# Low parts of the weight sums move from GpSimd to VectorE, rstd moves to PSUM, ScalarE rounds the up weights ahead: one Trainium2 core

## The chip, the cores and the metric

One program runs on one core of a Trainium2 chip. Its engines are TensorE (PE: matrix products into PSUM), VectorE (DVE), ScalarE (ACT), GpSimd (POOL) and SyncE (SP, which only issues the loads of weights). The metric is the device time of one execution in microseconds (us); the median of three executions counts. Times below that are larger than the span of a stage are offsets from the start of the profiled execution.

## The reference, cut to what matters

Two layers work on 576 tokens (512 of a prompt, 64 of a running stream) with 1024 features. Layer 0 mixes tokens with a state-space mixer, layer 1 with a gated MLP; each layer ends with the same channel mixer, and only that part is touched here:

```python
def sq_relu_ffn(x, w1, w2):                      # w1 1024 x 4096, w2 4096 x 1024
    return jnp.square(jax.nn.relu(x @ w1)) @ w2

x = layer_norm(DN_ALPHA * x + mix, ln1_g[i], ln1_b[i])
x = layer_norm(DN_ALPHA * x + sq_relu_ffn(x, ffn_w1[i], ffn_w2[i]), ln2_g[i], ln2_b[i])
```

All inputs and outputs are fp32.

## The kernel before, in words

**Units.** Weights arrive as units of 128 x 1024: the eight 128 x 128 tiles of one column of outputs. A ring of four slots holds them (`wraw`); SyncE loads unit u when TensorE has finished unit u-4. Features lie on the partitions, and the 576 tokens are two halves of 288.

**High and low parts.** Every fp32 product is three products of rounded numbers: high x high, high x low, low x high. So each unit needs a rounded copy `wh` and a low part `wl = wraw - wh` (written over `wraw`). In the channel mixer GpSimd makes both of an up unit: `split` (L624 to L627) waits for the load, rounds (L625) and subtracts (L627, one operation of 1024 columns).

**Order of the channel mixer** (`FFN_STEPS`). The 4096 hidden features are four chunks c of eight tiles. An up step (c, i) makes two tiles with two units (48 products each); eight up units are a chunk. A down step c has eight units and adds the chunk's part to the 1024 outputs. The order is: the up steps of chunk 0 and (1,0), then down 0; (1,1) to (1,3) and (2,0), then down 1; (2,1) to (2,3) and (3,0), then down 2; (3,1) to (3,3), then down 3. So five up steps (ten units) come ahead of down 0, and four ahead of downs 1 and 2. Down 3 isn't changed.

**An up unit after TensorE.** The layer norm ahead of the mixer is deferred: `xh`, `xl` hold the rows before it, and its mean and deviation come in afterwards. ScalarE copies two columns to `cd` (L1519); VectorE makes mean*c - product out of PSUM (L2219, `normalized`, which also frees TensorE's bank: `slot_evac`), then multiplies by `rstd` (L2222); ScalarE takes Relu (L1521), squares to `hq` (L1524) and rounds to `hid_h` (L1530). For chunks 0 to 2 VectorE makes the four sums of the step (`hidden_sums`, L2241 to L2245) and the low parts (L2233), ScalarE rounds the sums (L1535). `residual_tile` (L2227, L2230) normalizes one of the eight residual tiles with `rstd` and `mr`, and ScalarE scales it (L1541, `normed_residual`); this is done in the five up steps ahead of down 0, and down 0's first addition waits for all eight (`rn_ready`).

**A down pair.** Downs 0 to 2 work on two units a, b at a time (p = 0 to 3) with seven products of 2 x 2 blocks in place of eight (a Winograd form), so there are weight sums. `weight_sums` on VectorE makes s1 (L2274), s2 (L2277), the difference over b's lower half (L2278) and s4 (L2282), for the next pair while TensorE works on this one; the first pair's are made in the up step (c+1, 0). ScalarE rounds (`weight_sums_hi`, L1550 to L1558). GpSimd makes seven low parts of 512 columns (`split_sums`, L644): a lower, s1, b lower, s2, a upper, s4, b upper. TensorE (`sum_products`, L816) runs 84 products in four phases of 24, 24, 24 and 12:

```python
pe.wait_ge(m.slot_evac[s0], slot_turn(u))        # phase 1
pe.wait_ge(m.slot_evac[s1], slot_turn(u + 1))    # phase 2
pe.wait_ge(S.st_acc, 3 * q + 1)                  # phase 3
pe.wait_ge(S.st_acc, 3 * q + 2)                  # phase 4
```

beside waits for the low parts that each phase reads. VectorE's `down_pair` adds the results: D1 (L2294) after phase 1, then s1, s2 and the difference of the next pair; D2 (L2299) after phase 2, then s4 and D3 (L2303 or L2305); in down 2 four additions more (L2309 to L2314, the folds); D4 (L2318) after phase 3, which frees slot s0 for the next pair's phase 1; D5 (L2320) after phase 4, which frees s1. Behind pair 0 and pair 1 VectorE also makes the hidden sums and low parts of step (c+1, 0).

What the engines do, in which order, is written out by hand for each engine; semaphores join them.

Of the kernel before, what the change touches and what calls it, by code (L numbers as in the profile page):

```python
# [617 lines left out]
def pool_program(pool, m, A):  # L618
# [20 lines left out]
    def split_sums(q, u):  # L639

        a, b = u % RING, (u + 1) % RING

# [4 lines left out]
        pool.wait_ge(S.ws_sum, 4 * q + 3)
        low(m.wl[:, a, 0:HALF], m.wraw[:, a, 0:HALF], m.wh[:, a, 0:HALF]).then_inc(S.ws_lo, 1)
        n = weight_sum(q, 0)
        pool.wait_ge(S.ws_hi, 4 * q + 1)  # L650
        low(m.sum_l[n][:, :], m.sum_s[n][:, :], m.sum_h[n][:, :]).then_inc(S.ws_lo, 1)
        pool.wait_ge(S.ws_hi, 4 * q + 2)
        low(m.wl[:, b, 0:HALF], m.wraw[:, b, 0:HALF], m.wh[:, b, 0:HALF]).then_inc(S.ws_lo, 1)
        n = weight_sum(q, 1)
        pool.wait_ge(S.ws_sum, 4 * q + 4)
        pool.wait_ge(S.ws_hi, 4 * q + 3)
        low(m.sum_l[n][:, :], m.sum_s[n][:, :], m.sum_h[n][:, :]).then_inc(S.ws_lo, 1)
        low(m.wl[:, a, HALF:UNIT], m.wraw[:, a, HALF:UNIT], m.wh[:, a, HALF:UNIT]).then_inc(S.w_ready, 1)
        n = weight_sum(q, 2)
        pool.wait_ge(S.ws_hi, 4 * q + 4)  # L660
        low(m.sum_l[n][:, :], m.sum_s[n][:, :], m.sum_h[n][:, :]).then_inc(S.ws_lo, 1)
        pool.wait_ge(S.w_hi, u + 2)
        low(m.wl[:, b, HALF:UNIT], m.wraw[:, b, HALF:UNIT], m.wh[:, b, HALF:UNIT]).then_inc(S.w_ready, 1)
# [77 lines left out]
def tensor_program(pe, m, A):  # L741
# [63 lines left out]
    def sum_products(layer, c, p, u0):  # L805
# [36 lines left out]
        pe.wait_ge(S.ws_lo, 5 * q + 5)  # L842
# [1798 lines left out]
```

## Time and profile before

| | |
|---|---|
| median of 3 executions | 1734.19 us (1731.69 to 1735.16) |
| the profiled execution | 1734.18 us, its span 1732.5 us |
| mean granted TensorE clock | 0.985 |
| busy: PE / DVE / ACT / POOL | 1652.2 / 1214.6 / 636.7 / 784.4 us |
| first up unit of layer 0's mixer to its third down (end) | 519.7 to 858.0 |
| third down of layer 1 ends | 1626.1 |
| GpSimd, mean of one: 1024-column subtraction (L627) / 512-column, direct (L644) | 2.51 / 1.39 us |
| ScalarE, mean of one: Relu / square / rounding to hid_h / scaling of a residual tile | 0.78 / 0.69 / 0.67 / 0.86 us |

Busy times add the durations of instructions; matmuls are pipelined and their ends are modelled, so TensorE's busy share says little of its pace. Where an engine starts late, the profile gives the idle time and what released it. In a line of the timeline the columns are start, duration, engine, source line, operation, output<-inputs, shape; an operation that two engines contend for is shown from its issue, so that its duration holds its wait.

### The profile page before, as it was taken

The page shows a single profiled execution, that of the slowest core. Times are in us where ns is not written, and L with a number is a line of the kernel's source. Part 1 is how long each engine was busy: PE and PEld are TensorE (multiplying, and loading weights), DVE is VectorE, ACT ScalarE, POOL GpSimd, SP SyncE. Part 2 cuts the span into 40 slices and gives each one's busy share as a digit, 9 for nine tenths or more (in the row PEclk, how much of TensorE's full clock was granted, in tenths as well). Part 3 has the DMA queues.
Part 4 walks back from the last instruction along what each step waited for, and adds up shares of the span by engine and source line. Part 5 has one row for each costly group of instructions (what it writes and reads, how often), then busy time and mean ns, then how long its engine had stood idle before and what let it go on. Part 6 is the DMA issues. An engine that isn't in the chain of part 4 may idle for free.

```text
span 1732.5 us, 30250 instructions
## 1 busy us (share of the span) xinstructions
PE 1652.2 (95%) x11954; PEld 1606.5 (93%) x11954; DVE 1214.6 (70%) x2016; ACT 636.7 (37%) x1051; POOL 784.4 (45%) x601
## 2 busy tenths in 40 slices
PE   9999999999998899898899999999998899997996
PEld 9999999999998899898899788999998899997996
DVE  7789999998658767757548724964368857667546
ACT  4465555555223524424132502210134514233125
POOL 0000000000666383874756355555554584856753
PEclk9999999999999999999999999999999999998998
DMA  5223333332222122222223322222221222322222
GB/s 196 92 74 109 98 99 109 98 95 68 91 74 74 62 91 80 83 88 62 75 75 95 122 85 86 92 79 74 76 83 62 66 93 74 94 79 72 74 86 68
DMA packets 44482, 149.54 MB, mean 86 GB/s; under 512 B 5057, under 2 KB 10817, under 8 KB 43073
## 3 DMA queue, kind: packets, MB, share of 16 engines
q1 hardware_dynamic: 37888, 129.98, 23.5%
q10 hardware_dynamic: 6464, 17.74, 3.3%
q8 instruction: 93, 1.52, 0.4%
q14 instruction: 37, 0.30, 0.1%
HBM read 142.55 MB, written 5.15 MB: 85 GB/s over the span
## 4 chain that ended last, share of the span: by engine, by line
PE 72%; DVE 15%; ACT 6%; issue 3%; POOL 2%; DMA 2%; ACTq 0%; DVEq 0%; SPq 0%; POOLq 0%
PE ps L762 43%; PE ps L816 10%; PE ps L1095 5%; DVE ta L2222 2%; DVE ta L2219 2%; ACT ta L1521 2%; PE ps L748 2%; PE ps L749 2%; PE ps L750 2%; DVE hid_l L2233 2%; DMA wraw<-wstream 2%; PE ps L800 1%; ACT hq L1524 1%; DVE hid_s L2243 1%; PE ps L996 1%
## 5 line engine op out<-in xcount | busy, mean ns | idle before, releaser
L762 PE MATMUL ps<-xh,wh 128*128 128x288 f32 x1888 | 411.7, 299 | 13.9 <-DVE ta L2219 12.7
L762 PE MATMUL ps<-xl,wh 128*128 128x288 f32 x1888 | 408.8, 298 | 0.0
L762 PE MATMUL ps<-xh,wl 128*128 128x288 f32 x1888 | 408.0, 298 | 0.0
L624 POOL TENSOR_TENSOR tick<-tick 128x1 f32<-128x1 f32 x136 | 43.1, 317 | 697.2 <-DVE wl L1687 428.4
L627 POOL TENSOR_TENSOR wl<-wraw,wh 128x1024 fp32r<-128x1024 f32 x136 | 341.7, 2512 | 11.3
L762 PEld LDWEIGHTS ps<-xh,wh 128*128 128x128 f32 x1888 | 306.5, 191 | 16.4 <-issue 16.3
L762 PEld LDWEIGHTS ps<-xh,wl 128*128 128x128 f32 x1888 | 307.9, 190 | 0.0
L762 PEld LDWEIGHTS ps<-xl,wh 128*128 128x128 f32 x1888 | 306.7, 190 | 0.0
L644 POOL TENSOR_TENSOR wl<-wraw,wh 128x512 fp32r<-128x512 f32 x96 | 133.1, 1386 | 177.3 <-ACT wh L1550 129.2
L762 PE MATMUL ps<-h,wh 128*128 128x288 f32 x1088 | 190.5, 297 | 0.0
L816 PE MATMUL ps<-hid_h,wh 128*128 128x288 f32 x384 | 119.1, 310 | 48.2 <-POOL sum_l L644 26.0
L762 PEld LDWEIGHTS ps<-h,wh 128*128 128x128 f32 x1088 | 159.7, 189 | 0.7 <-issue 0.4
L625 POOL TENSOR_SCALAR wh<-wraw 128x1024 fp32r<-128x1024 f32 x136 | 151.4, 1113 | 0.0
L2219 DVE SCALAR_TENSOR_TENSOR ta<-mean,cd,ps 128x576 f32<-128x576 f32 x64 | 51.9, 811 | 113.1 <-ACT cd L1519 113.1
L816 PEld LDWEIGHTS ps<-hid_h,wh 128*128 128x128 f32 x384 | 75.1, 196 | 54.7 <-issue 26.6
L762 PE MATMUL ps<-h,wl 128*128 128x288 f32 x544 | 116.5, 296 | 0.0
L816 PE MATMUL ps<-hid_l,wh 128*128 128x288 f32 x384 | 116.0, 302 | 0.0
L816 PE MATMUL ps<-hid_h,wl 128*128 128x288 f32 x384 | 115.9, 302 | 0.0
L644 POOL TENSOR_TENSOR sum_l<-sum_s,sum_h 128x512 fp32r<-128x512 f32 x72 | 114.6, 1591 | 0.0
L1521 ACT ACTIVATE ta<-ta,cd 128x576 f32<-128x576 f32 x64 | 49.8, 778 | 153.4 <-DVE ta L2222 153.4
L816 PE MATMUL ps<-hid_h,sum_h 128*128 128x288 f32 x288 | 87.7, 305 | 0.0
L762 PEld LDWEIGHTS ps<-h,wl 128*128 128x128 f32 x544 | 87.5, 189 | 0.0
(314 smaller groups left out, 3395.5 us busy)
## 6 DMA issues: line engine op xcount, KB each, us to landing
wraw<-wstream SPq DMA_DIRECT2D x240, 512.0 KB, 3.5
acb<-acum_scratch ACTq DMA_DIRECT2D x8, 1152.0 KB, 6.1
...
```

The source lines that it names most:

```text
L624: pool.tensor_tensor(m.tick[:, 1:2], m.tick[:, 0:1], m.tick[:, 0:1], ALU.add)
L625: pool.tensor_scalar(m.wh[:, s], m.wraw[:, s], 1.0, 1.0, ALU.mult, ALU.mult).then_inc(S.w_hi, 1)
L627: pool.tensor_tensor(m.wl[:, s], m.wraw[:, s], m.wh[:, s], ALU.subtract).then_inc(S.w_ready, 1)
L644: return pool.tensor_tensor(out, of, rounded, ALU.subtract)
L748: mm(out, w_hi, x[0], start=start, stop=False)
L749: mm(out, w_hi, x[1], start=False, stop=False)
L750: return mm(out, w_lo, x[0], start=False, stop=stop)
L762: last = mm(m.ps[:, 2 * s + h, 0:moving.shape[-1]], part, moving, start=(k, n) == (0, 0), stop=(k, n) == (KT - 1, 2))
L816: return mm(bank, w, hidden_place(m, c, i, part == 1)[:, x], start=start and (i, part) == (0, 0), stop=stop and (i, part) == (3, 2))
L1095: return mm(m.ps[0:n, V_BANK[t], :], x[:, k, t * P:t * P + n], w[:, s, kk * 512:kk * 512 + 512], start=(k, part) == (0, 0), stop=(k, part) ...
L1521: f(m.ta[:, j], m.ta[:, j], ACT.Relu, bias=m.cd[:, j, 1:2], scale=-1.0).then_inc(S.rl_ready, 1)
L2219: stt(halves(ta), m.mean[:, :, :], m.cd[:, j, 0:1], bank_pair(m, u % 2), ALU.mult, ALU.subtract).then_inc(m.slot_evac[u % 2], 1)
```

## The change

Four edits, in the up steps and downs 0 to 2 of both layers:

1. ScalarE rounds the up units (`weight_hi`, 128 x 1024), each placed ahead of the `hidden_unit` two units earlier; GpSimd only subtracts (`lows`, one operation of 1024 columns). Units 0 to 3 of a layer and down 3 keep `split`.
2. Of a down pair's seven low parts GpSimd keeps three (`direct_lows`: a lower, a upper, b upper); VectorE makes those of s1, s2, s4 and of b's lower half (`sum_low`), two of them between D3 and D4.
3. In the up step ahead of a down VectorE makes the first pair's sums and their four low parts before `normalized` of the step's first unit (before: the sums behind it).
4. `rstd`, and mean times `rstd`, stand in PSUM (banks 4 to 6), and the additions of `normalized` and `residual_tile` read them there; bank_p of pair p is 7-p in place of 4+p.

```diff
+    return m.ps[:, 4:7, HT:HT + T // 3]
...
+    def direct_lows(q, u):
         a, b = u % RING, (u + 1) % RING
+        pool.wait_ge(S.w_hi, u + 2)
+        pool.wait_ge(S.ws_sum, 4 * q + 3)
+        low(m.wl[:, a, 0:HALF], m.wraw[:, a, 0:HALF], m.wh[:, a, 0:HALF]).then_inc(S.wd_lo, 1)
+        pool.wait_ge(S.ws_sum, 4 * q + 4)
+        low(m.wl[:, a, HALF:UNIT], m.wraw[:, a, HALF:UNIT], m.wh[:, a, HALF:UNIT]).then_inc(S.w_ready, 1)
+        low(m.wl[:, b, HALF:UNIT], m.wraw[:, b, HALF:UNIT], m.wh[:, b, HALF:UNIT]).then_inc(S.w_ready, 1)
+
+    def lows(u):
+        s = u % RING
         pool.wait_ge(S.w_hi, u + 1)
...
+        low(m.wl[:, s], m.wraw[:, s], m.wh[:, s]).then_inc(S.w_ready, 1)
...
+        if p == 1:
+            pe.wait_ge(S.t_ready, 2 * hidden_pair(layer, c + 1, 0) + 2)
         pe.wait_ge(m.slot_evac[s0], slot_turn(u))
-        pe.wait_ge(S.ws_lo, 5 * q + 2)
+        pe.wait_ge(S.wd_lo, q + 1)
+        pe.wait_ge(S.ws_lo, 4 * q + 1)
...
-                hidden_unit(layer, c, i, 0, u0)
-                if i == 0 and c > 0:
-                    weight_sums_hi(pair_of(layer, c - 1, 0), u0 + DOWN_AT[c - 1])
-                hidden_unit(layer, c, i, 1, u0)
+                for j in range(2):
+                    at = UP_AT[c, i] + j
+                    if at + 2 in ups:
+                        weight_hi(u0 + at + 2)
+                    elif i == 0 and c > 0 and j == 0:
+                        weight_sums_hi(pair_of(layer, c - 1, 0), u0 + DOWN_AT[c - 1])
+                    hidden_unit(layer, c, i, j, u0)
...
-        tt(halves(ta), halves(ta), m.rstd[:, :, :], ALU.mult).then_inc(S.t_ready, 1)
+        tt(thirds(ta), thirds(ta), rstd_in_psum(m), ALU.mult).then_inc(S.t_ready, 1)
...
-        tt(r, r, m.mr[:, :, :], ALU.subtract).then_inc(S.rn_centred, 1)
+        tt(r, r, scaled_mean_in_psum(m), ALU.subtract).then_inc(S.rn_centred, 1)
...
+    def sum_low(q, u, j):
+
+        dve.wait_ge(S.ws_hi, 4 * q + (1, 3, 4, 2)[j])
+        if j == 3:
+            b = (u + 1) % RING
+            out, of, rounded = m.wl[:, b, 0:HALF], m.wraw[:, b, 0:HALF], m.wh[:, b, 0:HALF]
+        else:
+            n = weight_sum(q, j)
+            out, of, rounded = m.sum_l[n][:, :], m.sum_s[n][:, :], m.sum_h[n][:, :]
+        tt(out, of, rounded, ALU.subtract).then_inc(S.ws_lo, 1)
...
         if p < 3:
             weight_sums(q + 1, u + 2, 0)
+            sum_low(q + 1, u + 2, 0)
...
+        if p < 3:
+            sum_low(q + 1, u + 2, 3)
+            sum_low(q + 1, u + 2, 1)
         dve.wait_ge(S.gemm_done, u + 1)
...
         tt(lower, bank_pair(m, s0), lower, ALU.add).then_inc(m.slot_evac[s0], 1)
+        if p < 3:
+            sum_low(q + 1, u + 2, 2)
...
+                if i == 0 and c > 0:
+                    q, u = pair_of(layer, c - 1, 0), u0 + DOWN_AT[c - 1]
+                    for which in range(2):
+                        weight_sums(q, u, which)
+                    for j in (0, 3, 1, 2):
+                        sum_low(q, u, j)
                 normalized(layer, c, i, 0, u0)
```

**Order, first place.** VectorE in down 1 of layer 0, pair 0, from D1 to D5 (`r` from `ps` are the additions, `sum_s` and `wraw` the sums of pair 1). Before:

```order
L2294 TENSOR_TENSOR r_99<-ps,r_99 128x2x288
L2274 TENSOR_TENSOR sum_s3_140<-wraw_52 128x512
L2277 TENSOR_TENSOR sum_s0_137<-sum_s3_140,wraw_52 128x512
L2278 TENSOR_TENSOR wraw_52<-wraw_52 128x512
L2299 TENSOR_TENSOR r_99<-ps,r_99 128x576
L2282 TENSOR_TENSOR sum_s1_138<-wraw_52,sum_s0_137 128x512
L2305 TENSOR_TENSOR dsum_109<-ps,dsum_109 128x288
L2318 TENSOR_TENSOR r_99<-ps,r_99 128x576
L2320 TENSOR_TENSOR r_99<-ps,r_99 128x288
```

The same stretch of the changed kernel, whose line numbers are higher:

```order
L2331 TENSOR_TENSOR r_99<-ps,r_99 128x2x288
L2300 TENSOR_TENSOR sum_s3_140<-wraw_52 128x512
L2303 TENSOR_TENSOR sum_s0_137<-sum_s3_140,wraw_52 128x512
L2304 TENSOR_TENSOR wraw_52<-wraw_52 128x512
L2319 TENSOR_TENSOR sum_l3_136<-sum_s3_140,sum_h3_132 128x512
L2337 TENSOR_TENSOR r_99<-ps,r_99 128x576
L2308 TENSOR_TENSOR sum_s1_138<-wraw_52,sum_s0_137 128x512
L2343 TENSOR_TENSOR dsum_109<-ps,dsum_109 128x288
L2319 TENSOR_TENSOR wl_53<-wraw_52,wh_54 128x512
L2319 TENSOR_TENSOR sum_l0_133<-sum_s0_137,sum_h0_129 128x512
L2359 TENSOR_TENSOR r_99<-ps,r_99 128x576
L2319 TENSOR_TENSOR sum_l1_134<-sum_s1_138,sum_h1_130 128x512
```

Four subtractions (L2319) are new: one ahead of D2, two between D3 and D4, one behind D4.

**Order, second place.** ScalarE in up step (0,1) of layer 0. Before:

```order
L1519 ACTIVATE cd_111<-ps 128x2
L1521 ACTIVATE ta_127<-ta_127,cd_111 128x576
L1524 ACTIVATE hq_128<-ta_127 128x576
L1530 ACTIVATE hid_h1_113<-ta_127 128x288
L1519 ACTIVATE cd_111<-ps 128x2
```

The same of the changed kernel, from the end of step (0,0):

```order
L1220 ACTIVATE wh<-wraw 128x1024
L1534 ACTIVATE cd<-ps 128x2
L1536 ACTIVATE ta<-ta,cd 128x576
L1539 ACTIVATE hq<-ta 128x576
L1545 ACTIVATE hid_h_113<-ta 128x288
L1220 ACTIVATE wh<-wraw 128x1024
L1534 ACTIVATE cd<-ps 128x2
```

A rounding of a weight unit (L1220) stands ahead of each `cd` copy, with which a unit's treatment begins.

**Order, third place.** VectorE at up step (2,0) of layer 0, ahead of down 1. Before, `normalized` (L2219, L2222) of the first unit, the sums, `normalized` of the second:

```order
L2219 SCALAR_TENSOR_TENSOR ta_127<-mean_106,cd_111,ps 128x576
L2222 TENSOR_TENSOR ta_127<-ta_127,rstd_104 128x576
L2274 TENSOR_TENSOR sum_s0_137<-wraw_52 128x512
L2277 TENSOR_TENSOR sum_s1_138<-sum_s0_137,wraw_52 128x512
L2278 TENSOR_TENSOR wraw_52<-wraw_52 128x512
L2282 TENSOR_TENSOR sum_s2_139<-wraw_52,sum_s1_138 128x512
```

Changed:

```order
L2300 TENSOR_TENSOR sum_s0_137<-wraw_52 128x512
L2303 TENSOR_TENSOR sum_s1_138<-sum_s0_137,wraw_52 128x512
L2304 TENSOR_TENSOR wraw_52<-wraw_52 128x512
L2308 TENSOR_TENSOR sum_s2_139<-wraw_52,sum_s1_138 128x512
L2319 TENSOR_TENSOR sum_l0_133<-sum_s0_137,sum_h0_129 128x512
L2319 TENSOR_TENSOR wl_53<-wraw_52,wh_54 128x512
L2319 TENSOR_TENSOR sum_l1_134<-sum_s1_138,sum_h1_130 128x512
L2319 TENSOR_TENSOR sum_l2_135<-sum_s2_139,sum_h2_131 128x512
L2245 SCALAR_TENSOR_TENSOR ta_127<-mean_106,cd_111,ps 128x576
L2248 TENSOR_TENSOR ta_127<-ta_127,ps 128x576
```

Eight operations now stand ahead of the first unit's `normalized`, which frees the bank that the down's first phase writes.

## Rows read from the trace of the kernel before

**Rows 1.** Waits of TensorE: line, what ended them; total us, times, longest.

```profile
PE ps L816 <- POOL sum_l L644: 26.0, 18, 4.7
PE ps L816 <- DVE r L2318: 15.2, 6, 3.0
```

**Rows 2.** Layer 0's mixer by stage (up, down 0, up, down 1, up, down 2).

```profile
core 0: us, PE busy (x) PEld busy (x) DVE busy (x) ACT busy (x) POOL busy (x), PEclk, DMA share, GB/s
519.70:591.85 72.15, 61.05 (x435) 60.43 (x433) 59.88 (x66) 34.33 (x57) 30.14 (x22) 0.95 0.23 74
591.85:641.03 49.18, 47.33 (x338) 46.48 (x339) 34.13 (x39) 15.74 (x23) 42.43 (x32) 0.97 0.22 67
641.03:695.98 54.95, 51.38 (x385) 51.17 (x384) 32.88 (x38) 21.04 (x38) 27.98 (x22) 1.00 0.29 95
695.98:744.70 48.72, 45.98 (x338) 44.92 (x339) 36.19 (x39) 14.99 (x22) 43.13 (x32) 1.00 0.22 67
744.70:799.75 55.05, 51.37 (x385) 51.16 (x384) 32.84 (x38) 21.30 (x38) 27.71 (x22) 1.00 0.29 95
799.75:858.01 58.26, 50.10 (x336) 49.20 (x337) 41.64 (x52) 13.92 (x21) 43.99 (x32) 0.91 0.20 59
```

**Rows 3.** Timeline of GpSimd.

```profile
700.06 1.30 POOL L644 TENSOR_TENSOR sum_l<-sum_s,sum_h 128x512 fp32r<-128x512 f32 x1
...
718.20 1.30 POOL L644 TENSOR_TENSOR wl<-wraw,wh 128x512 fp32r<-128x512 f32 x1 [3.43 <-DVE wraw L2278]
719.45 1.75 POOL L644 TENSOR_TENSOR sum_l<-sum_s,sum_h 128x512 fp32r<-128x512 f32 x1
```

**Rows 4.** Timeline of VectorE.

```profile
525.51 2.96 DVE L2227 TENSOR_TENSOR r<-r,rstd 128x576 f32<-128x576 f32 x1
...
541.94 0.74 DVE L2227 TENSOR_TENSOR r<-r,rstd 128x576 f32<-128x576 f32 x1
...
688.86 0.81 DVE L2219 SCALAR_TENSOR_TENSOR ta<-mean,cd,ps 128x576 f32<-128x576 f32 x1
...
700.20 1.71 DVE L2274 TENSOR_TENSOR sum_s<-wraw 128x512 f32<-128x512 f32 x1
...
715.31 0.75 DVE L2294 TENSOR_TENSOR r<-ps,r 128x576 f32<-128x576 f32 x1
...
717.37 0.69 DVE L2278 TENSOR_TENSOR wraw<-wraw 128x512 f32<-128x512 f32 x1
...
718.64 1.41 DVE L2282 TENSOR_TENSOR sum_s<-wraw,sum_s 128x512 f32<-128x512 f32 x1
...
720.33 0.74 DVE L2318 TENSOR_TENSOR r<-ps,r 128x576 f32<-128x576 f32 x1
```

**Rows 5.** Timeline of ScalarE.

```profile
522.96 0.15 ACT L1519 ACTIVATE cd<-ps 128x2 f32<-128x2 f32 x1
...
571.50 0.15 ACT L1519 ACTIVATE cd<-ps 128x2 f32<-128x2 f32 x1
...
575.18 0.15 ACT L1519 ACTIVATE cd<-ps 128x2 f32<-128x2 f32 x1
...
583.72 0.15 ACT L1519 ACTIVATE cd<-ps 128x2 f32<-128x2 f32 x1
...
587.40 1.04 ACT L1550 ACTIVATE wh<-wraw 128x1024 fp32r<-128x1024 f32 x1
588.35 0.61 ACT L1552 ACTIVATE sum_h<-sum_s 128x512 fp32r<-128x512 f32 x1
...
681.24 0.15 ACT L1519 ACTIVATE cd<-ps 128x2 f32<-128x2 f32 x1
```

**Rows 6.** TensorE in one down pair without a wait, from the chain that ended last.

```profile
629.64 11.39 PE ps L816 x84
```

**Rows 7.** The 3.2 us behind restarts of TensorE; columns as in group 2.

```profile
591.90:595.10 3.20, 3.20 (x13) 3.20 (x14) 1.61 (x2) 1.49 (x3) 3.20 (x3) 0.50 0.00 0
...
1614.10:1617.30 3.20, 3.18 (x24) 3.18 (x25) 0.33 (x1) 0.00 (x0) 3.20 (x5) 1.00 0.33 124
```

More of the change, by code:

```diff
@@ L210, in __init__ @@
         self.ws_lo = sem("ws_lo")
+        self.wd_lo = sem("wd_lo")
         self.st_done = sem("st_done")
@@ L552, in pair_banks, with thirds, rstd_in_psum, scaled_mean_in_psum @@
     s0, s1 = u % 2, (u + 1) % 2
-    return tuple(m.ps[:, n, 0:HT] for n in (2 * s0, 2 * s0 + 1, 2 * s1, 2 * s1 + 1, 4 + p))
+    return tuple(m.ps[:, n, 0:HT] for n in (2 * s0, 2 * s0 + 1, 2 * s1, 2 * s1 + 1, 7 - p))
+def thirds(ap):
+    return ap.rearrange("p (a b) -> p a b", a=3)
+def rstd_in_psum(m):
+    return m.ps[:, 4:7, HT:HT + T // 3]
+def scaled_mean_in_psum(m):
+    return m.ps[:, 4:7, 0:T // 3]
 def spread(ap, n):
@@ L637, in run, with low @@
                 split(4 * i + u, u % RING, 16 * i + 16 * (u // RING + 1))
-    def split_sums(q, u):
+    def low(out, of, rounded):
+        return pool.tensor_tensor(out, of, rounded, ALU.subtract)
+    def direct_lows(q, u):
         a, b = u % RING, (u + 1) % RING
-        def low(out, of, rounded):
-            return pool.tensor_tensor(out, of, rounded, ALU.subtract)
-        pool.wait_ge(S.w_hi, u + 1)
[L647 to L663, printed above, removed]
+        pool.wait_ge(S.w_hi, u + 2)
[6 more added lines that the diff above has]
+        s = u % RING
+        pool.wait_ge(S.w_hi, u + 1)
+        low(m.wl[:, s], m.wraw[:, s], m.wh[:, s]).then_inc(S.w_ready, 1)
     def ffn(layer, u0):
@@ L669, in ffn @@
                 for j in range(2):
-                    split_one(u0 + UP_AT[c, i] + j)
+                    lows(u0 + UP_AT[c, i] + j)
             elif c < 3:
                 for p in range(4):
-                    split_sums(pair_of(layer, c, p), u0 + DOWN_AT[c] + 2 * p)
+                    direct_lows(pair_of(layer, c, p), u0 + DOWN_AT[c] + 2 * p)
             else:
@@ L841, in sum_products @@
         pe.wait_ge(S.st_acc, 3 * q + 1)
[L842 removed]
+        pe.wait_ge(S.ws_lo, 4 * q + 4)
         pe.wait_ge(S.w_ready, u + 1)
@@ L1433, in layer_norm_deferred @@
         act.wait_ge(S.d_dev, 2 * n + 1)
-        f(m.rstd[:, :, :], m.msq[:, :, :], ACT.Exp, scale=-0.5).then_inc(S.d_dev, 1)
+        if n == 1:
+            f(m.rstd[:, :, :], m.msq[:, :, :], ACT.Exp, scale=-0.5).then_inc(S.d_dev, 1)
+        else:
+            f(rstd_in_psum(m), thirds(m.msq[:, :, :].rearrange("p h t -> p (h t)")), ACT.Exp, scale=-0.5
+              ).then_inc(S.d_dev, 1)
     def early_bias(k):
@@ L1576, in ffn @@
                         hidden_sums_hi(layer, c + 1, 0)
+                for j in range(2):
+                    weight_hi(u0 + DOWN_AT[c] + 8 + j)
     act.wait_ge(S.tail_out, 16)
@@ L2107, in layer_norm @@
         dve.wait_ge(S.d_dev, 2 * n + 2)
-        tt(m.mr[:, :, :], m.mean[:, :, :], m.rstd[:, :, :], ALU.mult).then_inc(S.d_mr, 1)
+        if n == 1:
+            tt(m.mr[:, :, :], m.mean[:, :, :], m.rstd[:, :, :], ALU.mult).then_inc(S.d_mr, 1)
+        else:
+            tt(scaled_mean_in_psum(m), thirds(m.mean[:, :, :].rearrange("p h t -> p (h t)")), rstd_in_psum(m), ALU.mult
+               ).then_inc(S.d_mr, 1)
     def early_gate_first(k):
@@ L2339, in ffn @@
             if kind == "up":
+                if i == 0 and c > 0:
[4 more added lines that the diff above has]
+                        sum_low(q, u, j)
                 normalized(layer, c, i, 0, u0)
-                if i == 0 and c > 0:
-                    for which in range(2):
-                        weight_sums(pair_of(layer, c - 1, 0), u0 + DOWN_AT[c - 1], which)
                 for k in RESIDUALS.get((c, i), ())[0:1]:
```

11 lines of the change are left out of this document (7 added, 4 removed).

## The prediction

> **What bounds the kernel now.** I read the waits of TensorE first [rows 1]: 26.0 us behind GpSimd's low parts of weight sums and 15.2 us behind VectorE's D4. All of it lies in the two channel mixers, so the second view is layer 0's mixer by stage [rows 2]; layer 1's repeats it, 768.1 us later. An undisturbed down pair is 84 products in 11.39 us [rows 6], I take 11.3; four make 45.2, and the downs take 49.2, 48.7 and 58.3 us. Eight up units are 51.4 us of work and take 54.95 and 55.05: each such stage ends with TensorE waiting some 3.6 us for the down's first pair. The first stage loses most, 72.15 us with 61.05 busy. TensorE is the bound, and the loss is in hand-overs; so the question is when VectorE, ScalarE and GpSimd deliver.
>
> The third view is the timeline of two of them, because VectorE's times vary for one shape. `r<-r,rstd` takes 0.74 us alone and 2.96 beside a GpSimd operation [rows 4]. At 700.06 GpSimd starts a subtraction that ends at 701.36 [rows 3]; VectorE's s1, issued at 700.20, ends at 701.91 [rows 4], 0.55 us behind it. So two operations that read two SBUF operands each exclude one another for their whole length, and a lead of 0.14 us decides. Where both queue, they take turns: GpSimd's next operation ends at 721.20, 1.15 us behind VectorE's s4 at 720.05 [rows 3, 4]. The additions with an operand in PSUM (0.74 to 0.81 us) don't take part. The Trainium skill's page "SBUF — State Buffer", section "Who interferes with whom", has the rule: whoever issues first holds the shared port pair for the whole instruction, and a VectorE operation with one SBUF input stays out. By that rule the order of issue decides, which rival 1 turns over; the trace agrees (0.14 us).
>
> **The first up steps.** rstd in PSUM takes `normalized` and `residual_tile` out of this exclusion. That is a gain here only, where VectorE is late. An operation with rstd in PSUM I take at 0.75, as the additions that read PSUM; the bounds are the 0.74 alone and 0.81 of L2219 [rows 4]. Making rstd and its product there is once a layer, and pair 1's new wait for the step's `normalized` ends some 12 us before it: nothing. A step without collisions takes 12.22 us from `cd` to `cd` (571.50 to 583.72 [rows 5]). But ScalarE now rounds two units within each step, 0.95 us apiece (587.40 to 588.35 [rows 5]), at points where VectorE waits for `cd`: 14.1 us, against 12.86 of TensorE (two units, a quarter of 51.4), so here the chain of ScalarE and VectorE is the bound. Step (0,0) has no such rounding and one residual tile: its `cd` stays at 522.96 [rows 5], the next comes 12.2 us later, at 535.2. Three steps of 14.1 would bring the next `cd` to 577.5; VectorE's last operation ends 1.0 ahead of that (ScalarE's rounding), so that it is free for the sums at 576.5. Then the four sums (2.6), four low parts at 0.6, and between these GpSimd's three low parts, 1.15 each, on which VectorE waits in turn: 8.45 us, and `normalized` of unit 8 (0.81, with 0.2 for hand-overs) ends at 586.0. That frees down 0's first bank. Before, it began at 591.85 [rows 2]: **5.85 less**. TensorE is through with unit 9 at some 578.5 (unit 8 can't start before GpSimd's low part, 2.5 us behind the `cd` at 563.3, and two units take 12.86) and idles some 7.4 us. GpSimd's 1024-column low parts (2.5 us) start behind ScalarE's rounding, while VectorE does PSUM work; I cost them at nothing, and rival 4 has the price if that cover is gone.
>
> **A steady down pair.** Count from D1. D1, s1, s2, the difference and D2 are 3.33 us in a row until s4 is issued (715.31 to 718.64 [rows 4]). A low part of 512 columns, two SBUF operands and the shape of the difference (0.69 [rows 4], some 0.1 of it under the next operation), I cost at 0.6; the bounds are 0.6 and the 1.71 of the row at 700.20. With one ahead of D2, s4 is issued at 3.93. GpSimd's first low part asks 0.14 us after the difference (718.06 to 718.20 [rows 3, 4]), runs when VectorE's low part is through, to 4.5, and s4 ends at 5.05. GpSimd's second starts 0.14 later and ends at 6.5; VectorE's next low part, issued 0.28 after s4 (as D4 is at 720.33 [rows 4], behind D3), waits for it and ends at 7.05; GpSimd's third goes between and ends at 8.2; the last low part ends at 8.75, and D4 at 9.4. D1 is 3.35 us behind the pair's start (24 of 84 products and the hand-over), so the next pair starts at **12.85 in place of 11.3**. Before, D4 came at 720.33, straight behind D3, and the pair hid everything. In down 2 the folds come between: two of them read PSUM and run under GpSimd's second operation, so D4 is 1.1 later, 13.95.
>
> **First and second pairs.** Pair 1's D1 stands behind the hidden sums, 0.2 more: 13.05. Pair 0 starts while VectorE and ScalarE still treat the step's second unit; the second `cd` comes 3.7 us behind the first (571.50 to 575.18 [rows 5]), so `normalized` of that unit ends 4.2 us after the start, and D1 follows, 0.85 late. ScalarE's roundings for pair 1 come behind that unit's Relu and two squares (2.1, by the means in the table): the rounded s1 is there 1.4 after VectorE is ready for its low part, and s4 and all behind it wait, in part under GpSimd's turns. I take 2.6 over a steady pair: 15.5, and 16.5 in down 2. In down 0 D1 also waits for the last residual tile, 7.2 us after the start (the 4.2, then Relu, two squares and the scaling of the last residual tile, 3.0): 3.85 late, 16.65. Pair 3 prepares nothing: 11.3.
>
> **The starts of downs 1 and 2.** TensorE bounds these up steps. The last step's second `cd` comes with unit 23's end, 38.65 us into the stage; from there VectorE is free after 7.6 (681.24 to 688.86 [rows 4, 5]), at 46.25. Sums, low parts and GpSimd's turns take 8.45, `normalized` 0.9: the down starts at 55.55, which is 0.6 and 0.5 later than before [rows 2]. The order of before had `normalized` first and waited for GpSimd; the wait only changes its owner.
>
> **The sum for one layer.** First stage -5.85. Down 0: 16.65 + 13.05 + 12.85 + 11.3 = 53.85 for 49.2, +4.7. Down 1: 15.5 + 13.05 + 12.85 + 11.3 = 52.7 for 48.7, +4.0. Down 2: 16.5 + 13.95 + 13.95 + 11.3 = 55.7 for 58.3, -2.6. Starts +1.1. Together **+1.35**.
>
> **The clock.** Of 14 restarts of TensorE behind idle times of 2.0 to 4.7 us, 8 run about half of the next 3.2 us or all of it at the lower level of the clock (1.2 GHz, granted 0.50), 6 at 1.00; the first and the last stand in [rows 7]. Each low one costs about 1.4 us (13 products done in place of 24). The stage times of before hold their own. In the sum above nothing is charged for those of after: five pair starts per layer behind 2.7 to 4.4 us of idle time, 5 x 8/14 x 1.4 = 4.0, and 0.6 for the starts of downs, which VectorE's lateness mostly hides. So +5.95 per layer, **+11.9** for two, on the profiled execution's 1734.18 (which equals the median): **1746**.
>
> **Rivals.** (1) *VectorE's low part goes first*, at the turn behind s4. I have GpSimd ahead by 0.14 us there. If VectorE wins, its low part is over before GpSimd's second operation begins, and only one of GpSimd's lies ahead of D4: 1.2 less per pair, nine pairs a layer, 10.8. Idle times fall to about 0.4, the clock term to 1. Per layer 1.35 - 10.8 + 1 = -8.45: 1717, faster. It decides from some 0.7 us per pair on. For it: the lead is no longer than GpSimd's answer to a semaphore; against it: the row at 700.20, where 0.14 was enough. With no exclusion at all D4 would be on time in all 18 pairs and the starts 3.4 earlier, 26 less per layer, 1682; [rows 3, 4] speak against that, and I keep it out of the range. (2) *Half of that*: the turns cost VectorE 0.6 less a pair, -5.4 a layer: 1735, no change. (3) *Every start is slow*: the four idle times of 1.6 to 2.0 us too are followed by the lower clock, 9 x 1.4 a layer: 1763. (4) *The 1024-column operation meets the hidden sums* in the up steps, 2 us of waiting (0.74 against 2.96 [rows 4]) in some ten steps a layer, where ScalarE's chain, with 1.9 us of rounding more in each step, has no slack left: 20 a layer, above 1766. Against it: the squares come some 3 us after GpSimd's operation starts.
>
> **How the numbers follow.** What a measurement of this kernel can tell from no change is about 0.2%, 3.5 us. The forecast, with (3), has 0.56, (4) 0.06, (2) 0.16, (1) with all else that is faster 0.22. So faster 0.22, same 0.16, slower 0.62. The range goes from (1) to (3), 1717 to 1766; the forecast's own is 1738 to 1763.
>
> **What would show it.** Right: down 0 starts near 586; TensorE waits in every down ahead of phase 1 behind D4 or a low part of VectorE, 1.5 to 3 us; low parts between D3 and D4 take 1.2 to 1.7 us in place of 0.68; `ta<-ta,ps` stays at 0.75. Wrong, to the faster side: D4 ends less than 8.5 us after D1. To the slower: hidden sums of 2.5 us in the up steps, or TensorE waiting for `wl` of an up unit.

## The result and the profile after

The changed kernel takes **1746.12 us** (median of four, 1744.32 to 1748.55) against 1733.29 (four, 1731.69 to 1735.16): the ratio is 1.0075, 95% interval [1.0057, 1.0092]. It is slower by 12.8 us, 0.75%, and the interval excludes 1. The profiled execution took 1745.29 us, with a span of 1743.6 and a mean granted clock of 0.981. GpSimd's busy time fell from 784.4 to 572.1 us and VectorE's from 1214.6 to 1199.5; ScalarE's rose from 636.7 to 693.4. TensorE bounds the kernel, so what counts is how long it waits: over the whole span, 66 us before and 76 after. Its three largest waits after, in the order of [rows 1]:

```profile
PE ps L824 <- issue: 34.0, 10, 4.1
PE ps L824 <- DVE r L2359: 22.7, 12, 2.6
PE ps L824 <- DVE ta L2245: 13.9, 2, 7.0
```

and one of the kernel before that isn't in [rows 1]:

```profile
PE ps L762 <- DVE ta L2219: 12.7, 4, 5.6
```

GpSimd's 26.0 us are gone, and so are these 12.7 us that up units waited for `normalized`. D4 is now L2359, and TensorE waits for it at 12 pair starts. The two waits of 7.0 us are the starts of down 0, behind `normalized` of unit 8. The ten put down to "issue", up to 4.1 us, are the starts of downs 1 and 2 (four) and of pair 1 in each down (six), where the profile names no releaser. Read from the timeline, they too follow `normalized` and D4 by 0.1 us: `normalized` ends at 694.65 and down 1 starts at 694.75; D4 ends at 601.92 and 710.11, and the pairs start at 602.03 and 710.21.

Layer 0's mixer by stage, as in [rows 2], each window from the first product of a stage to that of the next:

```profile
519.79:585.74 65.95, 58.25 (x434) 57.80 (x433) 48.81 (x67) 38.26 (x59) 19.54 (x10) 0.98 0.25 81
585.74:639.21 53.47, 47.45 (x336) 46.78 (x337) 40.51 (x54) 19.68 (x29) 18.56 (x11) 0.96 0.20 61
639.21:694.75 55.54, 51.54 (x386) 51.33 (x385) 30.84 (x41) 25.44 (x40) 19.84 (x9) 1.00 0.30 94
694.75:750.03 55.28, 49.68 (x337) 49.01 (x337) 39.80 (x52) 18.84 (x28) 18.26 (x11) 0.91 0.20 59
750.03:805.55 55.52, 51.53 (x386) 51.32 (x385) 30.85 (x41) 25.44 (x40) 19.85 (x9) 1.00 0.30 94
805.55:864.43 58.88, 49.72 (x336) 49.06 (x337) 42.02 (x64) 18.14 (x27) 17.52 (x11) 0.92 0.18 55
```

The first stage is 6.2 us shorter, the downs are 4.3, 6.6 and 0.6 longer, and downs 1 and 2 start some 0.5 later each: +6.3 in all (344.64 against 338.31). Layer 1 adds 4.8 (1294.36 to 1637.28, 342.9, against 338.1). That is the 11.1 between the two profiled executions.

A steady pair on VectorE (down 0, pair 2 of layer 0, which starts at 614.98), against [rows 4]; D1 is L2331, the sums L2300 to L2308, the low parts L2319, D4 L2359:

```profile
618.55 0.76 DVE L2331 TENSOR_TENSOR r<-ps,r 128x576 f32<-128x576 f32 x1 [1.40 <-PE ps L824]
...
621.22 0.69 DVE L2319 TENSOR_TENSOR sum_l<-sum_s,sum_h 128x512 fp32r<-128x512 f32 x1
621.82 0.75 DVE L2337 TENSOR_TENSOR r<-ps,r 128x576 f32<-128x576 f32 x1
622.49 1.13 DVE L2308 TENSOR_TENSOR sum_s<-wraw,sum_s 128x512 f32<-128x512 f32 x1
623.54 0.45 DVE L2341 COPY dsum<-ps 128x288 f32<-128x288 f32 x1
623.91 1.63 DVE L2319 TENSOR_TENSOR wl<-wraw,wh 128x512 fp32r<-128x512 f32 x1
625.46 1.76 DVE L2319 TENSOR_TENSOR sum_l<-sum_s,sum_h 128x512 fp32r<-128x512 f32 x1
627.15 0.74 DVE L2359 TENSOR_TENSOR r<-ps,r 128x576 f32<-128x576 f32 x1
```

and GpSimd beside it, against [rows 3]:

```profile
621.45 1.62 POOL L655 TENSOR_TENSOR wl<-wraw,wh 128x512 fp32r<-128x512 f32 x1 [7.75 <-DVE wraw L2304]
623.70 2.98 POOL L655 TENSOR_TENSOR wl<-wraw,wh 128x512 fp32r<-128x512 f32 x2 [0.63 <-DVE sum_s L2308]
```

The low part at 621.22 goes ahead of GpSimd's first and takes 0.69. s4 is issued at 622.49, while GpSimd's first runs until 623.07, and ends 0.55 us behind it, at 623.62. GpSimd's second is issued at 623.70, 0.21 ahead of VectorE's low part at 623.91, which then takes 1.63; the third goes between that and the low part at 625.46, which takes 1.76. D4 ends at 627.89, 9.34 us behind D1 (before: 5.76, by the rows at 715.31 and 720.33 of [rows 4]), and the next pair starts at 627.95. Over the whole profile VectorE's low parts take 1.07 us (`sum_l`, 72 of them) and 1.42 us (`wl`, 24) in the mean.

### The profile page after: what moved, and what is told of

Same layout as the page of the kernel before. It is cut to its first block, busy times and chain, and to the rows that moved or that the text cites. A ratio compares the mean times of both kernels' runs of the same rounds, so it can differ in the third digit from the quotient of the medians.

```text
span 1743.6 us, 30238 instructions
## 1 busy us (share of the span) xinstructions
PE 1654.1 (95%) x11954; PEld 1610.3 (92%) x11954; DVE 1199.5 (69%) x2112; ACT 693.4 (40%) x1107; POOL 572.1 (33%) x393
## 4 chain that ended last, share of the span: by engine, by line
PE 79%; DVE 13%; ACT 4%; issue 4%; DMA 0%; ACTq 0%; DVEq 0%
PE ps L770 51%; PE ps L824 9%; PE ps L1106 5%; DVE sum_l L2319 2%; PE ps L756 2%; PE ps L757 2%; PE ps L758 2%; PE ps L808 1%; DVE wl L2319 1%; PE ps L1007 1%; PE ps L990 1%; DVE sum_s L2308 1%; DVE ta L2245 1%; ACT ta L1536 1%; DVE ta L2248 1%
## 5 line engine op out<-in xcount | busy, mean ns | idle before, releaser
L655 POOL TENSOR_TENSOR wl<-wraw,wh 128x512 fp32r<-128x512 f32 (+1 forms) x128 | 246.3, 1934 | 494.6 <-ACT wh L1220 260.0
L639 POOL TENSOR_TENSOR tick<-tick 128x1 f32<-128x1 f32 x80 | 23.9, 298 | 608.0 <-DVE wl L1709 428.5
L642 POOL TENSOR_TENSOR wl<-wraw,wh 128x1024 fp32r<-128x1024 f32 x80 | 202.4, 2531 | 6.7
L1220 ACT ACTIVATE wh<-wraw 128x1024 fp32r<-128x1024 f32 x111 | 117.1, 1055 | 115.4 <-DMA wraw<-wstream 115.0
L640 POOL TENSOR_SCALAR wh<-wraw 128x1024 fp32r<-128x1024 f32 x80 | 90.4, 1130 | 0.0
L824 PE MATMUL ps<-hid_l,sum_h 128*128 128x288 f32 x288 | 89.5, 311 | 0.0
```

Of the source, the lines that this page charges most:

```text
L640: pool.tensor_scalar(m.wh[:, s], m.wraw[:, s], 1.0, 1.0, ALU.mult, ALU.mult).then_inc(S.w_hi, 1)
L642: pool.tensor_tensor(m.wl[:, s], m.wraw[:, s], m.wh[:, s], ALU.subtract).then_inc(S.w_ready, 1)
L824: return mm(bank, w, hidden_place(m, c, i, part == 1)[:, x], start=start and (i, part) == (0, 0), stop=stop and (i, part) == (3, 2))
L1220: f(m.wh[:, u % RING], m.wraw[:, u % RING], ACT.Copy).then_inc(S.w_hi, 1)
```

## The experiments

Ratios are to the kernel before, run beside each kernel on the same chip (its medians there 1732.99 to 1734.8). Each median is of four or five executions. The table has the stages of layer 0 from the first products of each: up steps to down 0, down 0, up, down 1, up, down 2.

| run | us | ratio, 95% interval | stages of layer 0, us |
|---|---|---|---|
| before | 1733.29 | 1 | 72.2, 49.2, 55.0, 48.7, 55.1, 58.3 |
| changed | 1746.12 | 1.0075 [1.0057, 1.0092] | 66.0, 53.5, 55.5, 55.3, 55.5, 58.9 |
| D4 first (1) | 1710.05 | 0.9869 [0.9854, 0.9884] | 66.0, 48.1, 55.5, 47.5, 55.5, 52.6 |
| rstd in SBUF (2) | 1779.24 | 1.0266 [1.0252, 1.0280] | 74.3, 55.0, 59.2, 52.3, 59.2, 61.4 |
| edits 1 and 4 (3) | 1705.14 | 0.9840 [0.9826, 0.9853] | 63.8, 49.0, 53.5, 48.5, 53.7, 55.4 |
| GpSimd's cut (4) | 1685.05 | 0.9723 [0.9710, 0.9737] | 62.8, 47.4, 52.4, 46.3, 52.4, 52.3 |
| two of 512 (5) | 1744.21 | 1.0067 [1.0053, 1.0081] | 66.0, 55.0, 55.5, 52.7, 55.5, 57.4 |
| edit 3 undone (6) | 1744.89 | 1.0062 [1.0049, 1.0076] | 63.6, 57.9, 53.3, 53.6, 53.6, 62.3 |
| edit 4 alone (7) | 1715.25 | 0.9896 [0.9881, 0.9911] | 66.1, 49.2, 55.0, 48.5, 55.4, 55.7 |
| (1) and (6) together (8) | 1707.44 | 0.9852 [0.9837, 0.9867] | 63.6, 50.9, 53.3, 48.2, 53.6, 55.2 |
| (3), folds behind D4 (9) | 1690.73 | 0.9752 [0.9739, 0.9766] | 63.8, 49.2, 53.5, 48.1, 53.7, 47.7 |
| (9), first rounding early (10) | 1687.37 | 0.9730 [0.9717, 0.9744] | 64.1, 49.3, 53.1, 48.1, 53.1, 47.7 |

**(1) D4 ahead of the low parts.**

```diff
         if p < 3:
-            sum_low(q + 1, u + 2, 3)
-            sum_low(q + 1, u + 2, 1)
...
         tt(lower, bank_pair(m, s0), lower, ALU.add).then_inc(m.slot_evac[s0], 1)
         if p < 3:
+            sum_low(q + 1, u + 2, 3)
+            sum_low(q + 1, u + 2, 1)
             sum_low(q + 1, u + 2, 2)
```

> The changed kernel, but D4 stands directly behind D3 (in down 2 behind the folds) and VectorE's three low parts of b's lower half, s2 and s4 stand behind D4. My theory (the two low parts ahead of D4, lengthened by GpSimd's turns, are what makes a steady pair 12.95 us): D4 ends when phase 3 is through, about 7.3 us behind D1, steady pairs are back at 11.3 to 11.5, nine pairs a layer gain 1.6 each, so about 1717 us (1712 to 1724). Rival A (the pair is bound by something else on VectorE's or ScalarE's way, the late s4 for example): pairs stay near 12.9, 1746. Rival B (the wait moves from phase 1 to phase 2, which needs two of the low parts that now stand behind D4): half comes back, about 1731.

Measured 1710.05: 36 us come back from the order of three operations. The same pair on VectorE:

```profile
615.43 0.74 DVE L2331 TENSOR_TENSOR r<-ps,r 128x576 f32<-128x576 f32 x1
...
619.36 1.12 DVE L2308 TENSOR_TENSOR sum_s<-wraw,sum_s 128x512 f32<-128x512 f32 x1
620.41 0.45 DVE L2341 COPY dsum<-ps 128x288 f32<-128x288 f32 x1
620.98 0.76 DVE L2356 TENSOR_TENSOR r<-ps,r 128x576 f32<-128x576 f32 x1
621.65 0.77 DVE L2319 TENSOR_TENSOR wl<-wraw,wh 128x512 fp32r<-128x512 f32 x1
622.34 2.38 DVE L2319 TENSOR_TENSOR sum_l<-sum_s,sum_h 128x512 fp32r<-128x512 f32 x2
624.64 0.44 DVE L2362 TENSOR_TENSOR r<-ps,r 128x288 f32<-128x288 f32 x1
```

D4 ends 6.3 us behind D1 and no pair 1 to 3 of downs 0 and 1 waits. s4 still takes 1.12, so GpSimd's first turn costs nothing; D4 behind two contended operations is the loss of such a pair. Rivals A and B fall. The gain is larger than the 29 us I had summed: the downs of layer 0 are 5.4, 7.8 and 6.3 us shorter, 19.5 where nine pairs of 1.6 make 14.4, since pair 1's longer waits (2.93 and 2.55 us) and the low clock behind one of them go too. In down 2 of layer 0 pairs 1 to 3 still wait 1.6 to 1.7 us; there D4 stands behind the folds, which (9) moves.

**(2) rstd in SBUF.** Edit 4 undone:

```diff
-        tt(thirds(ta), thirds(ta), rstd_in_psum(m), ALU.mult).then_inc(S.t_ready, 1)
+        tt(halves(ta), halves(ta), m.rstd[:, :, :], ALU.mult).then_inc(S.t_ready, 1)
```

and the same for `residual_tile`, and where both are made.

> The changed kernel with edit 4 undone: rstd and mean times rstd are in SBUF as in the kernel before. My theory (the gain of the first stage comes from rstd in PSUM, since two SBUF operands exclude GpSimd's low part): the multiplications by rstd take 2 to 3 us where they meet GpSimd's 1024-column low part, and with ScalarE's roundings in each step the first stage is at 72 us or more instead of 66; 1758 us at least, up to 1780. Rival (GpSimd's low part now starts behind ScalarE's rounding, at another time than the multiplication, so the place of rstd doesn't matter): 0.75 us as with PSUM, 1746.

Measured 1779.24, 33 us above the changed kernel. VectorE in the first stage, and GpSimd beside it:

```profile
552.01 0.81 DVE L2237 SCALAR_TENSOR_TENSOR ta<-mean,cd,ps 128x576 f32<-128x576 f32 x1 [0.73 <-ACT cd L1530]
552.86 2.10 DVE L2240 TENSOR_TENSOR ta<-ta,rstd 128x576 f32<-128x576 f32 x1
```

```profile
552.00 2.34 POOL L655 TENSOR_TENSOR wl<-wraw,wh 128x1024 fp32r<-128x1024 f32 x1 [8.49 <-ACT wh L1220]
```

The operation with one operand in PSUM takes 0.81 us under GpSimd's; the next, with two in SBUF, is done 0.62 behind GpSimd's end. ScalarE's rounding sets both off: it releases GpSimd and, with the `cd` behind it, VectorE. So edits 1 and 4 belong together: without 4, edit 1 makes the two meet in both units of the step (2.13 us at 558.70).

**(3) Edits 1 and 4 alone.** GpSimd keeps all seven low parts (`split_sums`), VectorE none:

```diff
-                    direct_lows(pair_of(layer, c, p), u0 + DOWN_AT[c] + 2 * p)
+                    split_sums(pair_of(layer, c, p), u0 + DOWN_AT[c] + 2 * p)
...
-            sum_low(q + 1, u + 2, 0)
...
+                normalized(layer, c, i, 0, u0)
                 if i == 0 and c > 0:
...
                         weight_sums(q, u, which)
-                    for j in (0, 3, 1, 2):
-                        sum_low(q, u, j)
-                normalized(layer, c, i, 0, u0)
```

> Edits 1 and 4 alone: GpSimd makes all seven low parts of a down pair, sums behind the first normalized, ScalarE's roundings of sums between the two units, as in the kernel before. My theory: the first stage keeps its gain of some 6 us a layer and the downs are those of before (49, 49 and 58 us), so 1734 - 12 = 1722 us (1717 to 1727). Rival (the gain of the first stage came from VectorE's low parts ahead of the down, in place of GpSimd's long run of seven): the first stage is no shorter than 70 us, 1731 to 1736.

Measured 1705.14, better than the kernel before and the changed one, and below the 1717 to 1727 that I expected. So edits 2 and 3 cost 41 us on top of edits 1 and 4. The first stage is at 63.8, 2.2 below the changed kernel's, so VectorE's low parts ahead of the down were a loss there, not the gain. I had missed that downs 1 and 2 start 1.5 us earlier too (55.0 to 53.5; (7) has the reason) and that down 2 is 2.9 shorter.

**(4) GpSimd's three low parts cut to 16 columns.**

```diff
-        low(m.wl[:, a, 0:HALF], m.wraw[:, a, 0:HALF], m.wh[:, a, 0:HALF]).then_inc(S.wd_lo, 1)
+        low(m.wl[:, a, 0:16], m.wraw[:, a, 0:16], m.wh[:, a, 0:16]).then_inc(S.wd_lo, 1)
...
-        terms((bank_p, wh_a, wl_a, 0, 0, c == 0, c == 2),
+        terms((bank_p, wh_a, wh_a, 0, 0, c == 0, c == 2),
```

and the same for the other two. The kernel leaves out most of these low parts, so it is only a measurement; TensorE multiplies by the rounded weights in their place.

> The changed kernel with GpSimd's three low parts of a down pair cut to 16 columns (this leaves most of these low parts out; TensorE multiplies by the rounded weights in their place, so that its work is the same). All four low parts of VectorE stay where they are. My theory (VectorE's four low parts would be hidden, and GpSimd's turns make them long): VectorE's low parts take 0.6 to 0.7 us, D4 ends 7.3 to 7.5 us behind D1, steady pairs 11.3 to 11.5, the downs start some 3.4 us earlier; nine pairs x 1.6 and three starts x 3.4 a layer, so about 1700 us (1692 to 1710). Rival (VectorE's own 2.4 us of added work ahead of D4 and of the starts is the loss, turns or not): steady pairs above 12.3, 1735 to 1746.

Measured 1685.05. VectorE's low parts, all where the change put them, in groups over the whole profile (count | busy us, mean ns):

```profile
L2319 DVE TENSOR_TENSOR sum_l<-sum_s,sum_h 128x512 fp32r<-128x512 f32 x72 | 49.2, 690 | 5.8 <-ACT sum_h L1569 5.8
...
L2319 DVE TENSOR_TENSOR wl<-wraw,wh 128x512 fp32r<-128x512 f32 x24 | 16.6, 692 | 0.0
```

1070 and 1424 ns in the changed kernel, 690 and 692 here. With the four low parts in place and no turns the loss is gone: downs 0 and 1 take 47.4 and 46.3 us, and there VectorE's added work by itself is hidden, but for three waits of 1.0 us ahead of pairs of down 1. In down 2 pairs 1 to 3 still wait 1.0 to 2.9 us. Downs 1 and 2 start 3.2 us earlier (55.5 to 52.4), as expected. The price was 61 us, not 46, and the 1685.05 is near the 1682 that the prediction had for no exclusion at all: the downs are 6.0, 9.0 and 6.6 shorter, the first stage 3.1. The run takes away GpSimd's own work on these parts together with the turns, so it doesn't part the two; (1) leaves the turns as they are and takes D4 out from behind them.

**(5) Two operations of 512 columns** for an up unit:

```diff
-        low(m.wl[:, s], m.wraw[:, s], m.wh[:, s]).then_inc(S.w_ready, 1)
+        low(m.wl[:, s, 0:HALF], m.wraw[:, s, 0:HALF], m.wh[:, s, 0:HALF])
+        low(m.wl[:, s, HALF:UNIT], m.wraw[:, s, HALF:UNIT], m.wh[:, s, HALF:UNIT]).then_inc(S.w_ready, 1)
```

> The changed kernel with GpSimd's low part of an up unit as two operations of 512 columns in place of one of 1024. My theory (since rstd is in PSUM, VectorE has little that excludes it in the up steps, and TensorE waits for these low parts only twice, 0.8 us): no difference from the changed kernel, 1746 us (1742 to 1750). Rival A (one long operation keeps VectorE out longer than two short ones, between which VectorE gets its turn): faster, 1735 or less. Rival B (two operations take longer in all and come late for TensorE): 1752 or more.

Measured 1744.21; the interval of its ratio, 1.0053 to 1.0081, overlaps that of the changed kernel, 1.0057 to 1.0092. Whether GpSimd's low part is one operation or two decides nothing here.

**(6) Edit 3 undone**, and ScalarE's roundings of the first pair back between the units:

```diff
+                normalized(layer, c, i, 0, u0)
                 if i == 0 and c > 0:
...
-                normalized(layer, c, i, 0, u0)
```

> The changed kernel with edit 3 undone: in the step ahead of a down VectorE makes normalized of the step's first unit first, then the four sums and their four low parts, and ScalarE rounds the weights of the first pair between the two units. My theory (as in the prediction: the wait only changes its owner, VectorE and ScalarE have the same work until pair 1 can start): the downs start up to 3 us earlier, pair 0 is longer by as much, 1744 us (1739 to 1749). Rival (phase 1 needs only the bank and the first low part, so an earlier start is kept): 2 to 3 us in each of six starts, 1728 to 1734.

Measured 1744.89, which the intervals don't tell from the changed kernel. The starts of layer 0's downs are 2.0 to 2.4 us earlier, 6.6 in sum. Pair 0 of the downs is 2.9, 1.0 and 0.9 longer (in down 0 19.16 us for 16.29), which gives 4.8 of these back; most of the rest goes into pairs that begin at the lower level of the clock, other ones than in the changed kernel. Over layer 0 the mixer takes 344.3 us for 344.6. At the six starts TensorE now waits for a low part (4.6 us at the longest), not for `normalized`:

```profile
PE ps L824 <- DVE r L2359: 22.7, 12, 2.6
PE ps L824 <- issue: 21.1, 6, 4.1
PE ps L824 <- DVE sum_l L2319: 16.8, 6, 4.6
```

**(7) Edit 4 alone**: the lines of edit 4 in the kernel before, and nothing else.

```diff
-                    lows(u0 + UP_AT[c, i] + j)
+                    split_one(u0 + UP_AT[c, i] + j)
```

The lines are shown against the kernel of (3), from which it also differs in that ScalarE's `weight_hi` of the up units is left out; `split_one` calls `split`, which waits for the load.

> The kernel before with edit 4 alone: rstd and mean times rstd in PSUM; GpSimd rounds the up units and makes all low parts, as before. My theory (the place of rstd makes the gain, ScalarE's rounding ahead only costs ScalarE time): the first stage is at 64 to 66 us a layer as with edits 1 and 4, 1705 us (1700 to 1712). Rival (ScalarE's rounding ahead is needed for it, since GpSimd has two operations a unit without it, and the low parts of the downs' first pairs come late behind them): a good part of the 28 us is missing, 1716 to 1733.

Measured 1715.25: outside the 1700 to 1712 of my theory, and just outside the rival's 1716 to 1733. Edit 4 is worth 18 us and edit 1, on top of it, 10. What edit 1 gives is seen in the hidden sums, in groups over the whole profile. Edit 4 alone, then edits 1 and 4:

```profile
L2274 DVE TENSOR_TENSOR hid_s<-hq,hid_s 128x288 f32<-128x288 f32 x24 | 33.0, 1375 | 0.8
...
L2276 DVE TENSOR_TENSOR hid_s<-hq,hid_s 128x288 f32<-128x288 f32 x24 | 23.2, 966 | 0.8
```

```profile
L2282 DVE TENSOR_TENSOR hid_s<-hq,hid_s 128x288 f32<-128x288 f32 x24 | 14.9, 621 | 0.8
L2280 DVE TENSOR_TENSOR hid_s<-hq,hid_s 128x288 f32<-128x288 f32 x24 | 14.9, 620 | 0.8
```

Without edit 1 GpSimd starts when a load lands, and its low part meets the hidden sums; with it GpSimd starts behind ScalarE's rounding, while VectorE does PSUM work. In the up steps ahead of down 1 of layer 0 the sums of two steps meet it; this is the second (VectorE, then GpSimd, edit 4 alone):

```profile
666.35 2.54 DVE L2274 TENSOR_TENSOR hid_s<-hq,hid_s 128x288 f32<-128x288 f32 x1
```

```profile
665.80 2.78 POOL L642 TENSOR_TENSOR wl<-wraw,wh 128x1024 fp32r<-128x1024 f32 x1
...
687.35 1.27 POOL L655 TENSOR_TENSOR wl<-wraw,wh 128x512 fp32r<-128x512 f32 x1 [18.77 <-ACT wh L1577]
```

The sum takes 2.54 us in place of 0.46, and down 1 starts 55.0 us into its stage, for 53.5 in (3). So a good part of the gain is missing, as the rival had it, but not for the rival's reason: ahead of this down GpSimd isn't late behind two operations a unit, it had been idle for 18.77 us when ScalarE's rounding released its first low part.

**(8) D4 first and edit 3 undone**, both diffs above.

> The changed kernel with D4 ahead of VectorE's three low parts (as in the run with D4 first, 1710.05 us) and edit 3 undone too. My theory (the place of the first sums is neutral): 1710 us (1705 to 1714). Rival (with D4 on time nothing gives the earlier starts back): 3 us in six starts, 1692 to 1700.

Measured 1707.44, against 1710.05: 2.6 us better, as my theory had it (1705 to 1714). The intervals of the ratios overlap, the times don't (1707.33 to 1707.57 and 1708.63 to 1712.01). The downs of layer 0 start 2.0 to 2.4 us earlier than with D4 first alone and are 2.9, 0.7 and 2.6 longer.

**(9) Edits 1 and 4, folds behind D4.** In down 2:

```diff
+        tt(lower, bank_pair(m, s0), lower, ALU.add).then_inc(m.slot_evac[s0], 1)
         if c == 2:
+            dve.wait_ge(m.slot_evac[s0], slot_turn(u) + 1)
             folds = 4 * (4 * layer + p)
...
             tt(upper, upper, repeat(d, 2), ALU.add).then_inc(S.st_fold, 1)
```

> Edits 1 and 4 alone (1705.14 us), and in down 2 the four folds stand behind D4 in place of ahead of it (D5 waits for them). My theory (in down 2 the folds, not the low parts, are what makes D4 late there, and VectorE has room for them behind it): the waits of 2.3 to 3.8 us ahead of pairs 1, 2 and 3 of down 2 are gone or below 0.5 us, 7 us a layer, and with them some low clock, about 1690 us (1685 to 1695). Rival (the folds then make D5 or the next D1 late, and the waits come back in phase 2): 1698 to 1705.

Measured 1690.73. Down 2 falls from 55.4 to 47.7 us; all waits for D4 (now L2369) together:

```profile
PE ps L837 <- DVE r L2369: 2.0, 6, 0.4
```

**(10) The first unit's rounding early**, on top of (9):

```diff
+                    elif i == 0 and c > 0 and j == 0:
+                        weight_hi(u0 + DOWN_AT[c - 1])
```

> As the run with edits 1 and 4 and the folds behind D4, and ScalarE rounds the first unit of a down's first pair ahead of the step's first unit (in place of behind it), so that GpSimd's first low part can start 1 us earlier. My theory (the start of each down waits for GpSimd's second low part, which waits for ScalarE's rounding): the waits of 2.0 and 2.2 us at the starts of downs 1 and 2 are 0.9 us shorter; at down 0 nothing, since ScalarE's chain is the bound there and only moves; 4 x 0.9, about 3 us less than the run without it. Rival (the rounding delays the treatment of the step's first unit by as much): no difference.

Measured 1687.37, 3.4 us less than (9); the intervals of the ratios still overlap by a hair, the times don't (1690.42 to 1692.32 and 1687.04 to 1688.2). The waits at the starts of downs 1 and 2 fell from 1.97 and 2.20 to 1.56 us, and the stages by 0.4 and 0.6; down 0's start is 0.4 later. So the size came out as expected, the place only in part, and the clock has a share in it: in layer 1 the 3.2 us behind the starts of downs 1 and 2 were granted 0.57 and 0.59 in (9) and 1.00 here, and these downs are 0.45 and 1.1 us shorter. It is the best version with all its low parts: 2.7% below the kernel before.

## Why the prediction was right

**First stage.** Predicted: sums from 576.5, down 0 from 586.0, TensorE idle 7.4 us. Measured:

```profile
576.43 0.68 DVE L2300 TENSOR_TENSOR sum_s<-wraw 128x512 f32<-128x512 f32 x1
...
578.96 1.76 DVE L2319 TENSOR_TENSOR sum_l<-sum_s,sum_h 128x512 fp32r<-128x512 f32 x1
580.64 1.75 DVE L2319 TENSOR_TENSOR wl<-wraw,wh 128x512 fp32r<-128x512 f32 x1
582.31 2.35 DVE L2319 TENSOR_TENSOR sum_l<-sum_s,sum_h 128x512 fp32r<-128x512 f32 x2
584.58 0.80 DVE L2245 SCALAR_TENSOR_TENSOR ta<-mean,cd,ps 128x576 f32<-128x576 f32 x1
```

Down 0 started at 585.74 after a wait of 6.92; the steps' `cd` came 13.97 us apart (549.12 to 563.09) where I had 14.1; `ta<-ta,ps` took 0.753 us in the mean of 64. Right. What I had not seen is that edit 1, which I counted as a cost (14.1 for 12.22 a step), is a gain of 10 us beside edit 4 alone (run 7): the 12.22 holds only for a step without collisions, and without edit 1 two of the first stage's steps take 15.10 and 14.16 (536.80 to 551.90 to 566.06 there). The prediction also took rstd in PSUM for a gain in the first up steps only. Run 2 shows that it counts in all of them once edit 1 is there: without it downs 1 and 2 start 59.2 us into their stages, with it 55.5.

**Steady pair.** Predicted from D1: s4 ends at 5.05, the low parts at 7.05 and 8.75, D4 at 9.4, the pair 12.85. Measured 5.07, 6.99, 8.67, 9.34 and 12.97. Run 1 shows that the position ahead of D4 makes the loss, run 4 that VectorE's low parts are short without GpSimd's operations between them. Rivals 1 and 2 fall: with a lead of 0.21 us at 623.70 GpSimd has the turn behind s4, and VectorE pays the full price of it. The Trainium skill's page "SBUF — State Buffer", section "Who interferes with whom", says that issue order decides who blocks; the 0.21 us agree.

**The other pairs**, layer 0, by the starts that the waits show (585.74, 602.03, 614.98, 627.95 and so on). Down 0: 16.29, 12.95, 12.97, 11.26, for 16.65, 13.05, 12.85, 11.3. Down 1: 15.46, 15.61, 12.94, 11.27, for 15.5, 13.05, 12.85, 11.3. Down 2: 16.64, 15.49, 14.00, 12.75, for 16.5, 13.95, 13.95, 11.3. Three of twelve are off by more than 0.4, by 2.6, 1.5 and 1.45, and each begins at the lower level of the clock (rows two to five; the first is down 0's pair 3, at full clock; columns as in [rows 7]):

```profile
627.95:631.15 3.20, 3.20 (x24) 3.20 (x25) 0.91 (x2) 1.06 (x1) 1.47 (x1) 1.00 0.55 164
...
710.21:713.41 3.20, 3.20 (x13) 3.20 (x14) 3.13 (x7) 0.65 (x1) 0.00 (x0) 0.50 0.24 93
713.41:716.61 3.20, 3.20 (x16) 3.20 (x15) 0.55 (x2) 1.98 (x3) 0.00 (x0) 0.53 0.00 0
...
822.19:825.39 3.20, 3.20 (x13) 3.20 (x14) 2.20 (x4) 0.63 (x1) 0.00 (x0) 0.50 0.02 8
...
851.68:854.88 3.20, 3.20 (x17) 3.20 (x18) 0.92 (x2) 1.53 (x2) 2.37 (x1) 0.69 0.26 104
```

**Starts of downs 1 and 2.** Predicted 55.55 both; measured 55.54 and 55.52. That the wait only changes its owner holds in the main: with `normalized` first (run 6) the downs of layer 0 start 6.6 us earlier in sum, and their pairs 0 take 4.8 of it back.

**Clock.** 4.6 a layer was predicted on top of +1.35. Of the five pair starts that it counted three were low in each layer. In layer 0 the three pairs above add 5.5, in layer 1 pairs 1, 2 and 3 of down 2 (15.42, 15.51, 12.56) add 4.3; one cost 1.3 to 2.6 us. The dearest is down 1's pair 1, where 24 products, from 710.58 to 716.35, came 0.24 us apart in place of 0.13. All six starts of downs were low too, and these cost nothing that the times show, since pair 0 isn't bound by TensorE: in down 1 the low clock made D1 wait 0.86 us for its products, and VectorE's first low part then waited only 0.52 for ScalarE's rounding where I had 1.4. So +6.3 and +4.8 measured for +5.95, and rival 3 falls: behind nine waits of 1.50 to 1.63 us the next 3.2 us were at 1.00.

**What was luck.** That the median came out within 0.2 us of 1746. The layers were off by +0.4 and -1.1 us, the change was 11.1 us between the profiled executions and 12.8 between the medians, and the four executions of the changed kernel lie 4.2 us apart. How many of the five pair starts would be low, and for how long, was a frequency from 14 restarts and not something that I could tell for each.

**Rival 4** falls as well: in the changed kernel the three hidden sums take 0.76, 0.46 and 0.46 us in the mean of 24 each, as alone. What it described is the state that run 7 shows, without ScalarE's rounding.
